# ScalarE stores its own staging tiles; new DRAM layouts, first convolution tap and step costs in a decoder layer

## The edit

Stores of the unconvolved stage tiles and of the token values vst and vvst are issued by ScalarE. The DRAM scratch tensors vml, sig, vv and selb are laid out by partition, so that each partition's part of a load is contiguous. The first tap of the convolution (and with it cacc's first write) is done by ScalarE from PSUM; GpSimd does the halo copies and the zeroing of row_t. The costs of sparse steps vary less with the number of query tiles. The first weight loads and casts are placed elsewhere in the plan, and the third x load waits for the identity.

```diff
@@ mixer_steps
-            out.append((("nv", s, n - 2), 0.1 + 0.2 * (hi - lo + 1)))
+            out.append((("nv", s, n - 2), 0.6 + 0.05 * (hi - lo + 1)))
-            out.append((("ns", s, n), 0.2 + 0.2 * (hi - lo + 1) + room))
+            out.append((("ns", s, n), 0.6 + 0.05 * (hi - lo + 1) + room))
@@ build_program
-    vml_d = scratch("vml", [nseq, T, 4, 130])
-    sig_d = scratch("sig", [nseq, T, 512])
-    vv_d = scratch("vv", [nseq, T, 4, 66])
+    vml_d = scratch("vml", [nseq, 128, 16, 4, 130])
+    sig_d = scratch("sig", [nseq, 128, 16, 512])
+    vv_d = scratch("vv", [nseq, 128, 16, 4, 66])
-    selb_d = scratch("selb", [nseq, 2, 32, T])
+    selb_d = scratch("selb", [nseq, 2, 4, 2, 16 * 512])
...
-        pool_at.setdefault(pos["nm", 1, 0, 0, 7], []).append(("const",))
-        pool_at.setdefault(pos[w13_units[2][0]], []).append(("w2", 0))
+        for q in range(3):
+            pool_at.setdefault(pos[w13_units[4 + q][0]], []).append(("w2", 0, q))
+        pool_at.setdefault(pos[w13_units[8][0]], []).append(("const",))
...
-        turns = [vs[44 * n // 14] for n in range(14)] + [vs[44 + 2 * n] for n in range(8)] + [vs[88 + 44 * n // 18] for n in range(18)]
+        turns = [vs[4 * n] for n in range(11)] + [vs[88 + 44 * n // 29] for n in range(29)]
...
             if st in stslot:
-                later(pos[st] + 2, "stage", st)
+                if st[0] == "pc":
+                    later(pos[st] + 2, "stage", st)
+                else:
+                    act_at.setdefault(pos[st] + 2, []).append(("stage", st))
...
-                later((pos["pu", st[1], st[2], st[3]] if st[4] == 1 else pos[st]) + 2, "pt", st)
+                if st[4] == 1:
+                    later(pos["pu", st[1], st[2], st[3]] + 2, "pt", st)
+                else:
+                    act_at.setdefault(pos[st] + 2, []).append(("pt", st))
@@ scalar_program
-            for st in plan:
+            def store(what, st):
+                act.wait_ge("evacuated", st)
+                if what == "stage":
+                    _, s, b, t, h = st
+                    c0 = b * TB + h * 512
+                    e.dma_start(out=fm_d[s, t, :, c0:c0 + 512], in_=stage[stslot[st]][:]).then_inc(*act.inc(f"stage_out{stslot[st]}", st, 16))
+                else:
+                    _, s, b, i, q3 = st
+                    if q3 == 0:
+                        e.dma_start(out=vml_d[s, :, 8 * b + i], in_=vst[i % 2][:]).then_inc(*act.inc(f"v_out{i % 2}", (s, b, i), 16))
+                    else:
+                        e.dma_start(out=vv_d[s, :, 8 * b + i], in_=vvst[i % 2][:]).then_inc(*act.inc(f"vv_out{i % 2}", (s, b, i), 16))
+
+            for at, st in enumerate(plan):
+                for what, x in act_at.get(at, []):
+                    store(what, x)
...
                         if cslot_free[st] is not None:
-                            act.wait_ge("convolved", cslot_free[st])
-                        e.copy(out=qpre[cslot[st]][:, 3:515], in_=d[:, :]).then_inc(*act.inc("evacuated", st))
+                            old = cslot_free[st]
+                            act.wait_ge("convolved", old)
+                            if tail_kept(old):
+                                act.wait_ge("halo", (("pf",) + old[1:], 1))
+                            act.wait_ge("conv_staged", old)
+                        if n_in_block(st) < 2:
+                            act.wait_ge("summed", ("y", 0, s, b, 1, 7, 1))
+                        act.wait_ge("const_sp", 0)
+                        e.copy(out=qpre[cslot[st]][:, 3:515], in_=d[:, :])
+                        e.activation(out=cacc[cslot[st]][:], in_=d[:, :], func=AF.Copy, scale=convw[:, CONV[t], 3:4]).then_inc(*act.inc("evacuated", st))
@@ vector_program
+                    dve.wait_ge("halo", (st, 0))
                     dve.wait_ge("evacuated", st)
-                    (halo copies of q[:, 0:3] and tails, the wait for conv_staged)
-                    e.tensor_scalar(out=a[:], in0=q[:, 3:515], scalar1=convw[:, c, 3:4], scalar2=None, op0=ALU.mult
-                                    ).then_inc(*dve.inc("conv_step", (st, 3)))
                     for r in (2, 1, 0):
...
-                    e.memset(row_t[:], 0.0).then_inc(*dve.inc("row_zero", st))
@@ gpsimd_program
+                (the memset of row_t at pg, and at pf:)
+                        if (b, h) == (0, 0):
+                            e.memset(q[:, 0:3], 0.0).then_inc(*pool.inc("halo", (st, 0)))
+                        else:
+                            e.tensor_copy(out=q[:, 0:3], in_=tails[:, c, :]).then_inc(*pool.inc("halo", (st, 0)))
+                        if tail_kept(st):
+                            pool.wait_ge("evacuated", st)
+                            e.tensor_copy(out=tails[:, c, :], in_=q[:, 512:515]).then_inc(*pool.inc("halo", (st, 1)))
@@ sync_program
+                    elif i == 2:
+                        sp.wait_ge("ident_in", 0)
...
-                    e.dma_start(out=selb_d[s, g, :, i * 512:(i + 1) * 512], in_=selT[0:32, :]).then_inc(*sp.inc("selb_out", op[1], 16))
+                    for a in range(2):
+                        e.dma_start(out=selb_d[s, g, i, a].rearrange("(j c) -> j c", j=16), in_=selT[a:32:2, :]
+                                    ).then_inc(*sp.inc("selb_out", op[1] if a else (op[1], 0), 16))
...
-                            src = bass.AP(selb_d.tensor, ((s * 2 + g) * 32 + 8 * q + a) * T + i * 512, [[0, 64], [2 * T, 4], [1, 512]])
+                            src = bass.AP(selb_d.tensor, ((((s * 2 + g) * 4 + i) * 2 + a) * 16 + 4 * q) * 512, [[0, 64], [1, 2048]])
...
-            sp.e.dma_start(out=mv[sl][:].rearrange("p c h d -> p c (h d)"), in_=vml_d[s, r0:r0 + 512].rearrange("(c p) h d -> p c (h d)", p=128)
+            sp.e.dma_start(out=mv[sl][:].rearrange("p c h d -> p (c h d)"), in_=vml_d[s, :, 4 * i:4 * i + 4].rearrange("p c h d -> p (c h d)")
```

More of the change, by code:

```diff
@@ L646, in build_program @@
         vs = [st for st in plan if st[0] == "v" and st[1] == 0 and st[2:4] != (0, 0)]
-        turns = [vs[44 * n // 14] for n in range(14)] + [vs[44 + 2 * n] for n in range(8)] + [vs[88 + 44 * n // 18] for n in range(18)]
+        turns = [vs[4 * n] for n in range(11)] + [vs[88 + 44 * n // 29] for n in range(29)]
         for c, v in zip(casts, turns):
             pool_at.setdefault(pos[v], []).append(("cast", v) + c)
-        sp_ops = []
+        sp_ops, act_at = [], {}
         def later(at, *op):
@@ L717, in build_program @@
         for kv in range(2):
-            later(pos[turns[4 * kv + 7]] + 2, "cw1", kv)
+            later(pos[turns[4 * kv + 6]] + 2, "cw1", kv)
         lp = [st for st in plan if st[0] == "pf"][-1]
@@ L1186, in vector_program @@
                     q, a = qpre[cslot[st]], cacc[cslot[st]]
+                    dve.wait_ge("halo", (st, 0))
                     dve.wait_ge("evacuated", st)
[L1188 to L1201, removed]
-                    e.tensor_scalar(out=a[:], in0=q[:, 3:515], scalar1=convw[:, c, 3:4], scalar2=None, op0=ALU.mult
-                                    ).then_inc(*dve.inc("conv_step", (st, 3)))
-                    dve.wait_ge("conv_step", (st, "halo"))
                     for r in (2, 1, 0):
-                        dve.wait_ge("conv_step", (st, r + 1))
+                        if r < 2:
+                            dve.wait_ge("conv_step", (st, r + 1))
                         ins = e.scalar_tensor_tensor(out=a[:], in0=q[:, r:r + 512], scalar=convw[:, c, r:r + 1], in1=a[:], op0=ALU.mult, op1=ALU.add)
@@ L1454, in load @@
                     unit = w2_units[n][0]
-                    for q in range(3):
+                    for q in what[2:] or range(3):
                         if n:
@@ L1486, in load @@
                     e.dma_start(out=dst, in_=src).then_inc(*pool.inc(f"cast{n % 4}", c, 16))
-            e.memset(half[:], -0.5).then_inc(*pool.inc("half_set", 0))
-            pool.wait_ge("half_set", 0)
+            e.memset(half[:], -0.5).then_inc(*pool.inc("ones_set", "half"))
+            pool.wait_ge("ones_set", "half")
             e.dma_start(out=ident_b[:], in_=cd["c_ident"][:, :]).then_inc(*pool.inc("ident_in", 0, 16))
@@ L1503, in gpsimd_program @@
                     e.tensor_tensor(out=r, in0=r, in1=half[:, 0:1], op=ALU.pow).then_inc(*pool.inc("rstd", st))
-                elif k == "pf" and st[3] == 0 and st[4] == 1:
-                    _, s, b, t, h = st
[L1506 to L1511, removed]
+                elif k == "pg":
+                    _, s, b, h = st
+                    if h:
+                        pool.wait_ge("transposed", ("pr3", s, b, 0))
+                    else:
+                        pool.wait_ge("summed", ("y", 0, s, b, 1, 7, 1))
+                    e.memset(row_t[:], 0.0).then_inc(*pool.inc("row_zero", st))
+                elif k == "pf":
+                    _, s, b, t, h = st
+                    if t in CONV:
+                        c, q = CONV[t], qpre[cslot[st]]
```

(37 more changed lines are left out.)

## What the kernel has to compute

```
x = x + 0.5 * swiglu(rmsnorm(x), w1, w3, w2)          # D 1024, DFF 2816
h = rmsnorm(x)
p = h @ w_in                                          # 2048 rows per sequence
qk = silu(causal_conv([mq, mk], conv_w))              # 4 taps, 1024 channels
y_ml = mlstm_chunkwise(q, k, v, i, f)  * sigmoid(mo)  # 4 heads x 128
y_ns = gates * (compressed, selected top 16 blocks of 64, window 512)
x = x + [y_ml, y_ns] @ w_out
x = x + 0.5 * swiglu(rmsnorm(x), w1', w3', w2')
out = rmsnorm(x)                                      # x: (16, 2048, 1024) float32
```

## Baseline

| | |
|---|---|
| median of 3 runs | 3285.81 us (3278.42 to 3286.2) |
| the profiled execution's own time | 3276.7 us |
| its span on the slowest core (core 7) | 3275.1 us |
| spans of the 8 cores | 3229.3 to 3275.1 us |
| TensorE busy, weight loads aside | 2916.4 us (89%) |
| VectorE, ScalarE, GpSimd busy | 1616.6, 1263.9, 533.1 us (49%, 39%, 16%) |
| 276 to 405 us, first projection: TensorE, VectorE, ScalarE busy | 108.72, 90.34, 71.10 of 129 us |
| 1270 to 1655 us, sparse steps of the first sequence: the same | 340.08, 178.88, 174.65 of 385 us |
| two pf tiles on TensorE, 16 matmuls of L804 in the chain | 3.45 us |
| granted TensorE clock, mean of core 7 | 0.966 |

### Its profile

One profiled execution on the slowest core, in us unless ns is written; L12 is line 12 of the kernel. 1 busy time (PEld: TensorE's weight loads), 2 busy tenths in 40 slices (PEclk: granted clock), 3 DMA queues, 4 the chain that ended last, 5 costly groups with the idle time before them and its releaser, 6 DMA issues.

```text
span 3275.1 us, 56497 instructions; the slowest of 8 cores (3229.3 to 3275.1 us)
## 1 busy us (share of the span) xinstructions
PE 2916.4 (89%) x17888; PEld 1376.7 (42%) x17888; DVE 1616.6 (49%) x3310; ACT 1263.9 (39%) x2273; POOL 533.1 (16%) x1026
## 2 busy tenths in 40 slices
PE   5998999999799888889878899878889889998998
PEld 2443444444344344444434444434444444444443
DVE  2335733483377474344565542666333554445434
ACT  2014611253144556434545530344334554445201
POOL 2001100001022323221210200132322321012000
PEclk9999999998799999999989998999999999999999
DMA  9586765563866454444365330784212623144211
GB/s 196 140 187 173 202 172 100 172 178 107 137 142 151 145 159 124 103 102 102 109 129 172 70 114 24 195 214 133 69 68 69 183 68 73 63 85 164 72 65 74
DMA packets 177415, 409.53 MB, mean 125 GB/s; under 512 B 19272, under 2 KB 101704, under 8 KB 169864
## 3 DMA queue, kind: packets, MB, share of 16 engines
q1 hardware_dynamic: 167416, 357.93, 38.8%
q0 software_dynamic: 9712, 47.99, 9.1%
HBM read 359.95 MB, written 117.49 MB: 146 GB/s over the span
## 4 chain that ended last, share of the span: by engine, by line
PE 70%; DVE 8%; DMA 7%; issue 6%; ACT 5%; SPq 3%; POOL 1%; DVEq 0%; ACTq 0%; POOLq 0%
PE dense L770 33%; PE dense L781 17%; PE aa L967 3%; PE dense L804 3%; ACT pt L1118 3%; PE pp L940 3%; PE dense L831 2%; PE dense L839 2%; DMA w<-w13b 2%; PE pp L862 2%; DVE cacc L1207 2%; PE xp L794 1%; PE pp L943 1%; DVE nh L1179 1%; DMA fm<-stage 1%
## 5 line engine op out<-in xcount | busy, mean ns | idle before, releaser
L770 PE MATMUL dense<-hT,w 128*128 128x512 bf16 x5632 | 1315.9, 386 | 34.0 <-DMA w<-w13b 17.5
L770 PEld LDWEIGHTS dense<-hT,w 128*128 128x128 bf16 x5632 | 531.6, 99 | 664.4 <-issue 107.8
L1118 ACT ACTIVATE pt<-pp 128x1024 bf16<-128x1024 f32 (+4 forms) x576 | 477.6, 829 | 517.4 <-PE pp L940 278.8
L997 ACT ACTIVATE tt<-dense 128x512 f32<-128x512 f32 x352 | 210.2, 597 | 821.7 <-PE dense L770 821.5
L1133 DVE SCALAR_TENSOR_TENSOR tt<-tt,dense 128x512 f32<-128x512 f32 x352 | 240.7, 684 | 408.6 <-ACT tt L997 408.5
L1164 DVE SCALAR_TENSOR_TENSOR xs<-dense,xs 128x512 f32<-128x512 f32 x256 | 176.6, 690 | 365.6 <-PE dense L781 365.3
L1154 DVE TENSOR_TENSOR aT<-tt,dense 128x512 bf16<-128x512 f32 x352 | 242.0, 688 | 179.7 <-PE dense L770 167.8
L781 PE MATMUL dense<-w2a,aT 128*128 128x512 bf16 x1024 | 267.7, 384 | 0.0
L781 PE MATMUL dense<-w2b,aT 128*128 128x512 bf16 x1024 | 266.2, 383 | 0.0
L804 PE MATMUL dense<-hT,w 128*128 128x512 bf16 x1024 | 243.1, 390 | 13.8 <-ACT row_a L1036 5.6
L1369 DVE TENSOR_TENSOR pt<-pt,mask 128x1024 bf16<-128x1024 bf16 x224 | 143.3, 640 | 198.8 <-ACT pt L1118 196.5
(11 more groups left out here) (167 smaller groups left out, 2725.4 us busy)
## 6 DMA issues: line engine op xcount, KB each, us to landing
w<-w13b SPq DMA_DIRECT2D x154, 512.0 KB, 4.1
xs<-x SPq DMA_DIRECT2D x32, 512.0 KB, 5.8
w2b<-w2b SPq DMA_DIRECT2D x16, 1024.0 KB, 10.7
xm<-xs SPq DMA_DIRECT2D x32, 512.0 KB, 2.8
fm<-stage SPq DMA_DIRECT2D x128, 128.0 KB, 3.3
xs<-xm SPq DMA_DIRECT2D x32, 512.0 KB, 5.4
out<-xs SPq DMA_DIRECT2D x32, 512.0 KB, 4.7
w2a<-w2b SPq DMA_DIRECT2D x14, 1024.0 KB, 7.2
```

Of the source, the lines that this page charges most:

```text
L770: ins = e.matmul(d[:, :], lhsT=w13[sl][:, 0 if k == "u" else 1, q, :], rhs=hT[:, q, h * 512:(h + 1) * 512], start=(q == 0), stop=(q == 7))
L997: e.activation(out=t[:], in_=dense[bank[st]][:, :], func=AF.Tanh, scale=0.5).then_inc(*act.inc("tanhed", st))
L1118: e.activation(out=pt[n % 3][0:r, :, c0:c1], in_=pp[0:r, :, c0:c1], func=AF.Exp, scale=SC_N).then_inc(*act.inc("exped", st))
```

## Timing with the edit

Run time went down by 1.7%.

| | before | after |
|---|---|---|
| median of all runs | 3282.2 us | 3226.63 us |
| mean of the runs compared | 3282.3 us | 3225.6 us |
| ratio, with its 95% interval | | 0.9827 (0.9804 to 0.9851) |
| span of the slowest core in the profiled execution | 3275.1 us | 3222.0 us |
| TensorE, VectorE, ScalarE, GpSimd busy | 2916.4, 1616.6, 1263.9, 533.1 us | 2905.6, 1575.7, 1302.5, 571.4 us |

The changed kernel is 1.7% faster. Of the 53 us between the two profiled spans, 42 us are idle time of TensorE and 11 us its busy time.

The account below looks back on a forecast made before the run. TensorE, busy for 89% of the span, was taken as the bound, leaving 358.7 us of idle time to win or lose in. The terms summed as 3286 - 18 - 10 - 4 - 4 = 3250 us, range 3215 to 3295 us.

Parts of the forecast that it names:

- Loads and casts: At the mixer's start: contiguous layouts need fewer descriptors and weight casts leave the third block, -4 us.
- Layouts: Part of the -4 us loads term at the mixer's start: contiguous layouts need fewer descriptors; no size of its own.
- Start: First transposes and one late weight tile: two w2 loads come later, third x load stands behind the identity, -10 us.
- Projections: Four projection stages: stores from ScalarE's own queue save some 20 us, slower convolution rounds give back 16 us, net -4 us.
- a round of 4.3 us: Projections: one convolution round, against 3.45 us of matmuls; about 8 convolutions in each of four stages lose 0.5 us each.
- Sparse pacing: Waits behind ScalarE's exponential, 48.4 and 41.6 us: dense groups between more partly masked steps shorten them, -18 us.
- a fifth back: Share of the 48.4 and 41.6 us exponential waits counted as regained, though full steps lose room: -18 us.
- The way to slower: ScalarE holds exponentials and evacuations: 64 convolutions cost TensorE 0.85 us each, 54 us; pacing gives nothing; about 3320 us; slower 0.14.

## Review

### Why the prediction's direction was right and its sum was too small

The forecast was 3250 us, 36 us less than before, and 3226.63 us was measured, 55.6 us less. The main cause is where the weight casts stand: copies from DRAM to DRAM on GpSimd's queue that turn weights into bf16 for later use. The changed kernel moves them away from stretches in which TensorE's own loads are tight, and with the old places put back alone it took 3259.3 us and not 3225.6 us (here and below, means of runs). The direction and the range came out, but of four terms only one was near its size, and that one for half of its reason. The step with the largest error is the term for the loads and casts.

- **Loads and casts, forecast at 4 us together: 33.7 us for the casts alone.** The prediction placed the gain at the mixer's start only. The traces show 9.9 us in the second block, where the old turns make 14 casts and the new 11, and 19.9 us in the first up stage of the third block, where 8 casts had run, four of them beside the mixer's first loads, and now none does. A cast is not waited for by TensorE, but it shares the DMA engines with what is: with 4.98 MB of casts in 92 us, and not 3.24 MB in 82 us, the weight tiles of 512 KB landed after 20.4 us and not 6.3 us. The stalls also cost clock: TensorE was at its lower level for 204 us before, 149 us in the changed kernel and 189 us with the casts put back. Its busy time fell too, by 11 us on the slowest core, where the prediction had held that only its 358.7 us of idle time could move. The sign was in the trace before the change: two weight loads in the chain of the second block took several times the 4.1 us that is their median over the kernel, while GpSimd issued casts. The prediction did not use these rows (start us, us, what):

```profile
536.86 27.73 DMA w<-w13b
...
573.96 21.92 DMA w<-w13b
```

- **Layouts, in the same term: 12.7 us.** With the four old DRAM layouts put back alone the kernel took 3238.3 us. The contiguous mask loads were worth it, not those at the mixer's start: with the old masks a load landed up to 40.2 us after its issue, and a weight tile behind them came 13.1 us late for TensorE.
- **Start, forecast at 10 us: 8.7 us, from one of its two parts.** The first up stage ends 8.7 us earlier, and on the profiled core the wait for its late weight tile fell from 11.5 to 3.2 us. Three w2 loads and five of constants stood ahead of that tile, not two w2 loads. Letting the third x load wait for the identity gave nothing: the first matmul of that stage started at 23.9 us before and at 24.5 us after (medians of the cores). The start was not tried alone; the stretch has no other part of the change in it.
- **Projections, forecast at 4 us net, 20 for the stores less 16 for the convolution.** Over the four projections the stages gain 9.9 us. The cost of the convolution was seen rightly, a round of 4.3 us forecast and 4.44 us measured, because ScalarE may make the first tap only when the convolution two before is staged. But it is larger: with the first tap alone given back to VectorE the kernel is 16.9 us faster than as changed, and with the halo copies given back too 24.5 us (15.7 and 20.9 us by the traces). The prediction let the convolutions off where token steps lie between; in those stretches, too, VectorE sat idle for 1.1 to 3.4 us before its taps until ScalarE had made the first one. The stores were worth far less than 20 us: put back on SyncE's queue they cost 1.4 us, within the uncertainty, and the waits for a stage slot did not return with them (26.1 us of ScalarE's time before, none with the stores on either queue). What removed those waits is not shown.
- **Sparse pacing, forecast at 18 us: nothing.** With the old costs of the sparse steps the kernel took 3223.2 us, no slower than 3225.6 us, and TensorE's waits for the exponential are 106.9 us before and 112.0 us after. The costs of all sparse steps of a sequence sum to 498 before and 491 after, so full steps lose the room that partly masked ones gain, and the waits only change places. The prediction had named that and still counted a fifth back.
- **The way to slower**, the evacuations held up behind the new wait, is what the convolution's part did, at 16 to 25 us and not 54 us.

That the time fell within the range is in part luck, as the errors partly cancelled: about 42 us too little for casts and layouts (33.7 and 12.7 us measured, 4 us forecast for both), against 18 us too much for the pacing, about 19 us too much for the stores and up to 9 us too little cost for the convolution. The parts do not add up to the whole. By the means, casts, layouts, stores and start give 33.7 + 12.7 + 1.4 + 8.7 us, and the convolution and the pacing take 24.5 and 2.5 us: 29.5 us, and not 56.7 us. By the traces, with 46.3 us for the casts, 9.0 for the layouts, 2.3 for the stores, 1.4 for the pacing, 8.7 for the start and 20.9 us lost by the convolution, they give 46.8 us, and not 55.9 us. So 9 to 27 us are from parts together or from small parts that were not tried, and that stays open; so does whether the casts are worth 34 or 46 us.

The Trainium skill, in "DMA: Bandwidth & Descriptors", section "Issuing engines are not separate DMA queues", says that DMAs started by ScalarE, SyncE and GpSimd run on the same 16 DMA engines and interleave, and that a second issuing engine saves only the issue time. The traces agree: with more casts on GpSimd's queue SyncE's loads landed after 20.4 and not 6.3 us, and moving 128 stores to ScalarE's queue was worth no more than the noise.

### What to carry to other kernels

Background transfers that nothing waits for (casts, write-backs) are to be placed by what else loads at that time: look for stretches where ordinary loads take several times their median to land (here 20 us and more against 4.1 us), and ask what a second queue issues there. A stall of TensorE can cost more than its length, as its clock may be at the lower level behind it. Before giving an operation to an engine with room, ask which new wait comes with it: here a 0.49 us operation was taken from VectorE and a ring between two engines was made, with 1.37 us idle in each round. Smoother costs in a static schedule gained nothing here, where the sum of the costs stayed almost the same (498 and 491) and the waits only changed places.

### What was not expected of the hardware

The issue of a load does not show that its landing will be late. In the busy stretch of block 2, SyncE's issue of a 512 KB weight load took 0.32 us, with the casts put back as in the changed kernel, though these loads landed after 20.4 us in the one and 6.3 us in the other. Issues did grow elsewhere: single issues of the mixer's first loads took up to 5.1 us with casts beside them and up to 3.5 us without, and a mask load up to 5.8 us with short runs and up to 3.4 us with long ones; such an issue holds back every load behind it in the queue.

The landing time of a 512 KB weight load rose 3.2 times when the casts beside it went from 3.24 MB in 82 us to 4.98 MB in 92 us, while the mean rate of all DMA in the two stretches was almost the same, 157 and 159 GB/s.
